# New instruction orders in the mixing stages and where rows are added, in a four-layer model kernel

### Which function is being tuned?

```python
def first_block(x, ...):
    for l in range(DEPTH):                       # DEPTH = 2
        h = rmsnorm(x, g_pre_mix[l])
        y = token_mixer(h, ...)                  # mLSTM heads + sliding-window attention
        x = x + rmsnorm(y, g_post_mix[l])        # "rows are added"
        h = rmsnorm(x, g_pre_ffn[l])
        y = conv_ffn(h, w_up[l], ffn_conv_w[l], w_down[l])
        x = x + rmsnorm(y, g_post_ffn[l])
    return x

# token_mixer, attention part: window of 128, 8 heads, 2 key/value heads
s = jnp.where(valid, q @ k.T * D ** -0.5, -jnp.inf)
mx = jnp.maximum(jnp.max(s), sink)
p = jnp.exp(s - mx)
o = (p / (jnp.sum(p) + jnp.exp(sink - mx))) @ v
# token_mixer, mLSTM part: num = sum_s (q k) w v ; den = sum_s (q k) w

# second block's mixing layer: pooling, neighbourhood attention with a bias
# and context keys, and retention with rotated queries and keys
rq = axial_rotary(heads(xs[4], RET_HEADS), *rope)
rk = axial_rotary(heads(xs[5], RET_HEADS), *rope) * HEAD_DIM ** -0.5
p = softmax(concat(q @ k_local.T + bias, q @ k_ctx.T)); o = p @ v
```

### What was edited?

Four places change their order, and one count grows. Where rows are added, VectorE's subtraction of a chunk comes after the scaling and the addition of the next chunk. After each product stage that collects squares, 22 idle products are issued in place of 20. In the first mixing stage, TensorE issues the weight sums of the recurrent part behind the attention unit's value products, and VectorE normalises a unit ahead of storing the rows of the unit before. In the second block's mixing stage, TensorE issues the second step's rotations and transposes in front of the third unit's scores.

```diff
                 if self.gain:
                     self.first.wait(dve)
                     scale_y(dve, self.gain, 0)
-                    for c in range(DC):
-                        dve.wait_ge(y_scaled.sem, y_scaled.at(self.y0 + c + 1))
-                        dve.tensor_tensor(X[:, c, 0:SEQ], X[:, c, 0:SEQ], Y[:, c, :], ALU.add).then_inc(added.sem, 1)
-                        if c + 1 < DC:
-                            scale_y(dve, self.gain, c + 1)
-                        dve.wait_ge(added.sem, added.at(self.y0 + c + 1))
-                        self.low(dve, c)
+                    for c in range(DC + 1):
+                        if 0 < c < DC:
+                            scale_y(dve, self.gain, c)
+                        if c < DC:
+                            dve.wait_ge(y_scaled.sem, y_scaled.at(self.y0 + c + 1))
+                            dve.tensor_tensor(X[:, c, 0:SEQ], X[:, c, 0:SEQ], Y[:, c, :],
+                                              ALU.add).then_inc(added.sem, 1)
+                        if c:
+                            dve.wait_ge(added.sem, added.at(self.y0 + c))
+                            self.low(dve, c - 1)
...
                             seg.sums.mean(pe, seg.tokens)
-                            idle(pe, 20, 3)
+                            idle(pe, 22, 3)
...
                             summed(s)
-                            if s % 2:
-                                weights_summed(s)
                         if 1 <= a <= U:
                             mixed(a - 1)
+                        if s < U and s % 2:
+                            weights_summed(s)
...
                             masked_max(a + 1)
+                        if 0 <= a < U:
+                            normed(a)
                         if 1 <= a <= U:
                             store_rows(a - 1)
-                        if 0 <= a < U:
-                            normed(a)
...
                     for s in steps:
                         n = s - R
-                        if s == 0:
+                        if s < min(2, R):
                             prepare(s)
                         if s + 1 < U:
                             scores(s + 1)
-                        if 0 < s < R:
+                        if 1 < s < R:
                             prepare(s)
```

### What does the profiler show before the change?

How to read it: one execution, slowest core, us unless ns; L and a number is a source line. 1 busy time by engine, 2 the same in 40 slices (tenths; PEclk the granted TensorE clock), 3 DMA queues, 4 the chain that set the end, 5 groups by cost and what they waited for, 6 DMA issues and landing times. The chain is left out here.

```text
span 2895.4 us, 35552 instructions
## 1 busy us (share of the span) xinstructions
PE 2824.7 (98%) x14502; PEld 2383.5 (82%) x14502; DVE 1763.7 (61%) x2639; ACT 1129.6 (39%) x1684; POOL 150.1 (5%) x172
## 2 busy tenths in 40 slices
PE   9989999999889999999989999999999999999999
PEld 7657888878467888889966999999999975788887
DVE  6667866677668757766766565435534137664563
ACT  5255424434445424342255333223323236543342
POOL 0101000010110000100020100000000002100001
PEclk9999999999999999999999999999999999999999
DMA  5303243233112242335610111121112121222322
GB/s 207 109 16 109 98 134 104 94 132 117 52 69 84 89 150 97 116 104 205 235 57 30 59 66 66 56 69 66 60 58 66 59 102 47 82 102 85 112 84 84
DMA packets 84179, 269.93 MB, mean 93 GB/s; under 512 B 9264, under 2 KB 12208, under 8 KB 83632
## 3 DMA queue, kind: packets, MB, share of 16 engines
q1 hardware_dynamic: 84016, 267.66, 27.2%
HBM read 265.52 MB, written 2.10 MB: 92 GB/s over the span
## 5 line engine op out<-in xcount | busy, mean ns | idle before, releaser
L1012 PE MATMUL PS<-HH,WH 128*128 128x512 f32 (+1 forms) x3032 | 1000.8, 367 | 10.8 <-DVE HL L730 2.0
L1012 PE MATMUL PS<-HH,WL 128*128 128x512 f32 (+1 forms) x3032 | 991.7, 364 | 0.0
L1012 PE MATMUL PS<-HL,WH 128*128 128x512 f32 (+1 forms) x3032 | 991.7, 364 | 0.0
L848 DVE TENSOR_TENSOR WL<-STAGE,WH 128x1024 fp32r<-128x1024 f32 (+2 forms) x420 | 482.6, 1151 | 491.0 <-ACT WH L842 491.0
L842 ACT ACTIVATE WH<-STAGE 128x1024 fp32r<-128x1024 f32 (+2 forms) x420 | 407.4, 973 | 622.8 <-DMA STAGE<-in_w_down 273.2
L1012 PEld LDWEIGHTS PS<-HH,WH 128*128 128x128 f32 x3032 | 558.2, 188 | 91.8 <-DVE HL L643 11.1
L1012 PEld LDWEIGHTS PS<-HL,WH 128*128 128x128 f32 x3032 | 559.3, 188 | 64.7 <-issue 2.2
L1012 PEld LDWEIGHTS PS<-HH,WL 128*128 128x128 f32 x3032 | 559.3, 188 | 64.4
L1012 PE MATMUL PS<-GH,WL 128*128 128x512 f32 (+1 forms) x880 | 294.7, 367 | 0.0
L1012 PE MATMUL PS<-GL,WH 128*128 128x512 f32 (+1 forms) x880 | 294.7, 367 | 0.0
L1012 PE MATMUL PS<-GH,WH 128*128 128x512 f32 (+1 forms) x880 | 294.7, 367 | 0.0
(11 more groups left out here) (231 smaller groups left out, 2453.2 us busy)
## 6 DMA issues: line engine op xcount, KB each, us to landing
STAGE<-in_w_up SPq DMA_DIRECT2D x176, 512.0 KB, 3.3
MODBUF<-in_w_mod SPq DMA_DIRECT2D x96, 512.0 KB, 4.2
STAGE<-in_w_in SPq DMA_DIRECT2D x84, 512.0 KB, 3.3
STAGE<-in_w_down SPq DMA_DIRECT2D x64, 384.0 KB, 3.1
STAGE<-in_w_down SPq DMA_DIRECT2D x64, 320.0 KB, 2.9
STAGE<-in_w_out SPq DMA_DIRECT2D x32, 512.0 KB, 4.5
BM<-in_na_bias SPq DMA_DIRECT2D x24, 256.0 KB, 2.6
CR<-in_const_ret SPq DMA_DIRECT2D x2, 1152.0 KB, 5.1
```

The source lines that it names most:

```text
L848: dve.tensor_tensor(WL[unit.slot][:, 0:size], STAGE[unit.slot][:, 0:size], WH[unit.slot][:, 0:size].bitcast(F32), ALU.subtract).then_inc(w ...
L1012: ins = pe.matmul(self.acc(tile, col, tn), w[:, c:c + P], r[:, k, t0:t0 + tn], start=(k == 0 and m == 0), stop=(k == seg.kc - 1 and m == 2))
```

### How fast was the old version?

| what | before |
|---|---|
| median of 3 runs | 2897.48 us (2897.3 to 2897.7) |
| profiled execution, its own time | 2897.09 us |
| its span | 2895.4 us |
| mean granted TensorE clock | 0.998 of full speed |
| TensorE matmul busy | 2824.7 us (98%) |
| VectorE busy | 1763.7 us (61%) |
| ScalarE busy | 1129.6 us (39%) |
| GpSimd busy | 150.1 us (5%) |
| DMA, mean | 93 GB/s |

### What did the forecast say?

TensorE was taken as busy for nearly the whole span, so only its waits, lying in latency chains, could be won: 2897.5 - 10 - 5 - 1 + 0.5 = 2882 us, range 2872 to 2891 us.

### Faster or slower?

Run time stayed within half a per cent, down by 0.16%.

The changed kernel takes 2892.65 us, the median of 20 runs (2891.56 to 2895.15), against 2897.52 us for the kernel before, also over 20 runs; the ratio is 0.9984, with a 95% interval of 0.9978 to 0.999. That is 4.9 us faster, under 0.2%, and outside the range of 2872 to 2891 us. The profiled execution took 2892.88 us, with a span of 2891.2 us and a mean granted clock of 0.996 (0.998 before).

What follows compares the result with a forecast made beforehand.

Steps and rivals of the forecast that it cites:

- The first mixing stage: TensorE's waits before a unit's transposes: normalising inside VectorE's wait and moving weight sums gain 10 us for both stages.
- the 10.7 us of waits ahead of the transposes: First mixing stage: TensorE's 22 waits for VectorE's two multiplications before a unit's transposes; most of this was to be gained.
- Where rows are added: VectorE's 9.8 us wait for ScalarE's high part is covered by the next scaling and addition: about 5 us over three heads.
- the 32 subtractions: Where rows are added: VectorE's subtractions behind its 9.8 us wait for ScalarE's high part; TensorE's weight loads lose 11.1 us behind them.
- the later first subtraction: Where rows are added: the first subtraction comes one addition later, so only about 5 us was credited.
- The idle products: Sixteen more at 0.13 us each would cost 2.1 us if none were hidden; most are hidden, so 0.5 us of cost.
- The second block's mixing stage: Rotations and transposes fill TensorE's waits for ScalarE's exponentials, 4.0 us together; after delays about 1 us of gain remains.
- two TensorE waits of 2.0 us: Second block: TensorE's waits of up to 2.0 us for ScalarE's exponentials, 4.0 us together, which rotations and transposes can fill.
- The hold at ScalarE's copies: Second block: the moved rotations and transposes hold TensorE at ScalarE's copies, one reason only about 1 us of 4.0 remains.
- The strongest way to the other side: VectorE's cycle already limits the first mixing stage, later first subtraction and idle products are paid in full: not faster, about 2898 us.

### Why was the prediction wrong: one of its four terms had the wrong sign?

The main cause of the outcome is that the second block's new order on TensorE costs 12 to 13 us, which takes back most of the 17 us that the other edits bring. With that order put back alone, the kernel takes 2880.33 us, 12.3 us less than the 2892.65 us with everything changed; with that order alone in the kernel before, it takes 2910.03 us, 12.8 us more than the 2897.28 us measured beside it. It makes VectorE wait for scores that TensorE issues late: 4.14 us in the first layer and 5.84 us in the second, where it came to them without a wait before.

- **The first mixing stage, predicted 10 us, brought 10.1 us.** The two stages became 5.33 and 4.80 us shorter. The mechanism, VectorE normalising inside its wait for the value products, holds as well: with the normalisation put back behind the row copy, and the weight sums still moved, both stages took 82.7 us in place of 79 us. The size has another make-up than the prediction gave, which took most of it from the 10.7 us of waits ahead of the transposes: those fell by 7.0 us, and the moved weight sums, which had no price of their own, brought 1.9 and 1.0 us without the normalisation.

- **Where rows are added, predicted 5 us, brought 7.3 us.** The direction and the mechanism were right, the term was too small. The stretch with two such heads became 4.84 us shorter, that with one 2.43 us, and that with none is unchanged at 804.08 us: 2.4 us a head. VectorE's wait for the high part fell from 9.8 to 1.4 us, and the weight loads' wait behind the subtractions (L643) from 11.1 to 2.0 us. Eight of the 32 subtractions that were counted, with 0.9 and 1.1 us of these waits before, belong to the opening, whose order did not change. It looks as if the later first subtraction, for which the term was set lower, took back less than was allowed, but that is not shown: this order was not run by itself, and these stretches also have four of the eight places with idle products.

- **The idle products, predicted 0.5 us of cost, are near that where they can be seen, but the price was wrong.** One product is two rows of the trace, and 20 of them took 4.46 us in the chain that ended last (0.22 us each, not 0.13), 22 took 4.91 us. The stretch of 804.08 us has two of the eight places and did not grow; the rest of the kernel, with the last two, grew from 427.37 to 427.84 us. The other four places stand in the stretches with heads, and their cost was not separated.

- **The second block's mixing stage, predicted 1 us of gain, cost 12.9 us in the two traces. This is the step that failed.** It said that rotations and transposes would fill two TensorE waits of 2.0 us, and it named the delay of the third unit's scores, but had no price for VectorE, which takes them. The hold at ScalarE's copies that it also named was 0.25 and 0.20 us a layer, as in the kernel before. Three things were missed. The rotations themselves have to wait for VectorE's additions of the step before: 2.89 us in place of the 1.98 us that were to be filled. Behind the rotations and five groups of transposes, the scores came so late that VectorE, which before came to the third unit without a wait, stood idle for 4.14 us in the first layer and 5.84 us in the second, and the second unit's transposes then waited 3.69 us for a row copy that VectorE does behind it. The order of the kernel before hid TensorE's wait from VectorE. With only the two rotations in front, TensorE still waited 2.89 us in either layer, but VectorE 3.21 and 1.56 us, and the stages were 3.3 and 1.6 us longer. Third, the granted clock fell in these waits: its mean was 0.57 from 2379 to 2383 us and from 2389 to 2397 us in the second layer, and the two rotations took 3.68 us in place of 1.98 us. With fillings of 12 and 15 idle products that kept the clock at 2.4 GHz, VectorE waited 4.14 us in either layer and the kernel took 2888.02 us: in the profiled executions the late scores cost 8.4 us over the two stages and the low clock 6.1 us (7.7 and 4.6 us in the medians). The first two figures are counted from the kernel with the order put back, and come to more than 12.9 us because the first layer of the kernel before had some low clock of its own (114.74 against 113.16 us).

The Trainium skill, "TensorE: Matmul & The Clock Gate", Terms, puts the penalty of a low clock at about the throttled time times the share of pulses withheld. By that page an estimate for the second layer is 12 us at 0.57, or 12 x 0.43 = 5.2 us; the run with the fillings gave 3.9 us back, and the measurement decides. The Trainium skill, "Perfetto Trace Analysis", Optimization Strategy, advises looking for gaps on the engine under study and making what they wait for start sooner or finish faster. The first mixing stage agrees (10.7 us of waits down to 3.7 us for the copy); in the second block the 2.0 us gap was not on the path, and other work put into it made it longer.

The chance of faster by over 0.2% was set at 0.89 on a sum whose weakest term had been credited without looking at what VectorE did at that moment; the measured 0.16% falls under "within 0.2%", which had been given 0.09. The heads brought 2.3 us more than their term, and by that luck the miss looks smaller than the failed term made it. The strongest way to the other side, about 2898 us, rested on VectorE as a limit in the first mixing stage, and that is not what happened either: those stages became 10.1 us shorter.

### What carries over to other kernels?

Before filling a wait of the busiest engine, ask which engine consumes what is issued next, and when it comes free: if that engine runs without a wait there, the wait may cost nothing, as here, and what is put in front can delay the consumer. Count also what the moved work itself waits for. The counterpart pays: in an engine that waits before a step, the work that is already ready goes in front of it (VectorE's normalisation ahead of its row copy brought 3.7 us a stage), as long as the step is not needed sooner.

### What did the runs show of the hardware?

The granted clock fell to 1.2 GHz (0.50 of full speed from 2392 to 2396 us) within stretches in which TensorE had waited 2.9 and 3.7 us between small matmuls. The view by stretches of the second layer after the change:

```profile
2364.00:2379.00 15.00, 10.74 (x59) 6.57 (x59) 9.60 (x16) 8.82 (x20) 5.31 (x5) 1.00 0.37 124
2379.00:2383.00 4.00, 3.81 (x7) 1.66 (x8) 1.69 (x5) 1.54 (x3) 1.31 (x2) 0.57 0.00 0
2383.00:2389.00 6.00, 4.09 (x38) 2.76 (x36) 2.40 (x4) 3.14 (x8) 1.23 (x1) 1.00 0.10 32
2389.00:2397.00 8.00, 5.71 (x25) 4.21 (x25) 5.64 (x11) 3.85 (x8) 2.38 (x3) 0.57 0.03 10
```

A wait of TensorE can thus cost more than its own length: the rotations right behind the first one took 1.7 us more. With only the rotations in front, the same wait of 2.89 us was followed by a low clock in the first layer (2.88 us for the rotations) and not in the second (1.98 us), so such a wait does not always bring it. An idle product of 128 columns costs 0.22 to 0.24 us of TensorE as two rows of the trace, and filling a wait with too many of them cost nearly as much as the low clock that they prevented: 98.32 us for the second layer's stage, against 99.03 us without them and 95.13 us with fewer.
